# Squares added pairwise on DVE, one scan per item behind an eviction, and SyncE's wait for the lower weights at the chunk's beginning

## The chip, the cores and the metric

The kernel runs as one program on all 8 cores of a Trainium2 chip. Each core has its own engines: TensorE (PE, with its weight load PEld), VectorE (DVE), ScalarE (ACT), GpSimd (POOL) and SyncE (SP, which here only issues DMAs). Engines walk their own instruction lists and wait for each other on semaphores. The metric is the device time of the slowest core in microseconds. The trace shown here is that of core 1, the slowest of the profiled execution.

## The reference, cut to what matters

One decoder layer works on 1024 prompt tokens and on 8 sample sequences of 8 new tokens. The input x (model width 1024) is normalised by its root mean square and projected to queries, keys and values of two groups of eight heads of width 64.

```python
def _rmsnorm(x, g):
    inv = lax.rsqrt(jnp.mean(jnp.square(x32), axis=-1, keepdims=True) + RMS_EPS)
    return (x32 * inv).astype(x.dtype) * g

def _sb_attend(q, k, v, mask, sb_bias):          # stick-breaking heads
    z = einsum(q, k) * hd ** -0.5 + sb_bias
    log_1m = jnp.where(mask, jax.nn.log_sigmoid(-z), 0.0)
    excl = lax.cumsum(log_1m, axis=3, reverse=True) - log_1m
    a = jnp.where(mask, jnp.exp(jax.nn.log_sigmoid(z) + excl), 0.0)
    return einsum(a, v)
```

The second group of heads is a dilated softmax attention with a bias looked up by distance. The sample tokens attend to a paged cache of 4096 past keys and values (stick-breaking) and to a window buffer (dilated). Both groups are normalised, projected back and added to x; then comes a squared-ReLU MLP of width 4096 with a residual, and a last normalisation. New keys and values and the moved window buffers are outputs too.

## The kernel before

Each core holds the keys and values of all 1024 prompt tokens and 8 sample tokens (1032 columns, in three banks of 344) and answers for 128 prompt tokens and one sample sequence (136 columns). `attention_stage` takes the time to about 384 us of the profile; `dense_stage` (output projection, MLP) follows, and the change does not touch it.

The attention stage is built around 24 projection chunks of 128 columns: 8 query chunks, and 16 key and value chunks (chunk numbers 4, 5, 6, 8, 10, 12, 14 and 15 to 23). A key or value chunk has three items, one per bank, and each item two half-items of 12 matmuls 128x344 (L630; the products high·high, high·low and low·high of a split of weights and x into two parts). Items 4 and 5 are interleaved and go through the banks in the order 2, 0, 1. The 96 half-items of these chunks are numbered m = 0 to 95. The class `Plan` writes one list of steps out by hand: `put(m, step)` hangs an attention step behind half-item m, and every engine walks this same list and does its own part of each step. Behind one half-item the steps stand in the order in which they were put, except that a `weigh` goes behind the others.

The steps that matter here:

- **score, weigh, turn** (one pair of heads at a time, `PROMPT_AT[pp]` = start, value, v_in). PE makes the scores in two pieces (L663), ACT gates them (L994, L995). For the stick-breaking pairs 0 to 3, `weigh` is a scan and a multiply on DVE over 128x1024 for one head (`broken`, L1259 and L1262), which wait for the gates of both pieces. PE turns the result (L678, four 128x128) at start + 5 to start + 8. For the dilated pairs 4 to 7, `weigh` is L1270, which needs a bias tile `at_stay`: SP loads it (`load_bias`, L373), POOL pads it (L558).
- **item**: DVE evicts the item's sums from PSUM (L1254 into `at_KT` or `at_VT`). PE may begin an item when the item two before it has been evicted.
- **kturn, sk, dk**: the sample tokens' past keys come through a ring of three buffers by indirect DMA from POOL (L540, first one when DVE has made the row numbers, L1179 and L1183), DVE transposes them (L1302), PE makes the sample scores (L734), ACT gates them, DVE scans them (L1315, L1320; for every second `sk`).
- **pick**: PE looks up the bias table (L879).
- **squares**: ACT squares x into four tiles of 128x688 for each bank, and `add_squares` sums them over the partitions with 8 matmuls of an all-ones matrix per bank (L891). ACT takes the root (L978), DVE its reciprocal (L1170), with which the evictions multiply. `x_low_parts` (L1224, DVE) makes the lower part of x.
- **weights**: SP loads a chunk's weights (`load_weights`, L448) into one of two buffers, ACT takes the upper part (`split`, L951), POOL the lower (`low`, L526). SP may load chunk c + 2 only when the lower part of chunk c is made (`wait_low`). Before, SP does so at the step at which that lower part is made. SP also issues bias loads for the samples (L493), stores of keys and values (L501) and moves of the window (L416), all in one queue in program order.

## Time and profile before

| | |
|---|---|
| time, median of 3 runs | 522.51 us (522.37 to 523.14) |
| profiled execution, its own time | 525.96 us |
| its span, slowest core (core 1) | 524.4 us (cores 519.2 to 524.4) |
| granted TensorE clock, mean of each core | 0.957 to 0.969 |
| PE busy | 472.5 us, 90% of the span |
| DVE, ACT, POOL busy | 192.1, 137.1, 88.5 us |

The profiled execution took 3.4 us longer than the median of the unprofiled runs. Start times in the rows are in microseconds from the span's start; a row's number behind the start is its length, and a bracket at its end tells how long the engine was idle before it and what ended that.

### The profile page before, as it was taken

How to read it: one execution, taken by the hardware profiler on the slowest of the kernel's cores; microseconds unless marked ns; L12 is line 12 of the kernel's file. 1: busy time of each engine (PE TensorE's matmuls, PEld its weight loads, DVE VectorE, ACT ScalarE, POOL GpSimd, SP SyncE). 2: the span in 40 equal slices, each digit the busy share in tenths (PEclk: the TensorE clock that was granted, in tenths of full speed). 3: DMA queues.
4: the chain of work that ended last, by engine and by line, in shares of the span. 5: the costliest groups of instructions: out<-in, count | busy, mean ns of one | idle time of the engine just before them, and what ended most of it. 6: DMA issues, size and time to landing. Idle time of an engine off the chain costs nothing. (4 is left out here: it accounts for less than half of the span.)

```text
span 524.4 us, 11339 instructions; the slowest of 8 cores (519.2 to 524.4 us)
## 1 busy us (share of the span) xinstructions
PE 472.5 (90%) x4294; PEld 429.0 (82%) x4294; DVE 192.1 (37%) x358; ACT 137.1 (26%) x278; POOL 88.5 (17%) x67
## 2 busy tenths in 40 slices
PE   4989996979996989999679997898789999999994
PEld 4978785869886879989559887797589999999994
DVE  3585439346366477233042233540221222200002
ACT  5373550522341443104212232241241000000001
POOL 1012313211330131614241723100000000000000
PEclk9989997988998998999969999998899999999998
DMA  8846552644875428545859585003799999999001
GB/s 227 283 139 195 152 138 73 197 119 129 210 179 167 140 109 162 170 113 156 181 135 222 145 203 122 1 6 81 252 326 342 336 340 346 335 318 343 5 1 43
DMA packets 27067, 93.62 MB, mean 179 GB/s; under 512 B 7077, under 2 KB 10405, under 8 KB 22117
## 3 DMA queue, kind: packets, MB, share of 16 engines
q1 hardware_dynamic: 21512, 75.02, 48.6%
q0 software_dynamic: 4816, 17.58, 11.9%
q8 instruction: 37, 0.61, 0.5%
q10 hardware_dynamic: 688, 0.30, 0.2%
q14 instruction: 14, 0.11, 0.1%
HBM read 91.31 MB, written 10.16 MB: 193 GB/s over the span
## 5 line engine op out<-in xcount | busy, mean ns | idle before, releaser
L630 PE MATMUL both_acc<-pr_x_parts,pr_w_hi 128*128 128x344 f32 x768 | 195.4, 340 | 9.1 <-DVE at_KT L1254 7.2
L630 PEld LDWEIGHTS both_acc<-pr_x_parts,pr_w_hi 128*128 128x128 f32 x768 | 134.8, 196 | 22.0 <-issue 19.8
L630 PE MATMUL both_acc<-pr_x_parts,pr_w_lo 128*128 128x344 f32 x384 | 125.2, 329 | 0.0
L630 PEld LDWEIGHTS both_acc<-pr_x_parts,pr_w_lo 128*128 128x128 f32 x384 | 74.9, 196 | 0.0
L526 POOL TENSOR_TENSOR pr_w_lo<-pr_w_raw,pr_w_hi 128x1024 fp32r<-128x1024 f32 x14 | 35.4, 2529 | 61.4 <-ACT pr_w_hi L951 61.3
L1009 ACT ACTIVATE at_wT<-at_turned 128x512 f32<-128x512 f32 x32 | 19.1, 598 | 97.0 <-PE at_turned L678 97.0
L540 POOL DMA_INDIRECT at_ring<-in_cache_sb_k,pr_k_rows x16 | 16.7, 1043 | 103.3 <-DVE at_kT L1302 67.1
L1629 ACT ACTIVATE de_square<-de_x 128x136 f32<-128x136 f32 x8 | 2.1, 308 | 108.9 <-DVE de_x L1641 108.9
L1603 PE MATMUL de_third<-de_h,de_w 128*128 128x136 f32 x256 | 30.0, 279 | 0.0
L1603 PEld LDWEIGHTS de_third<-de_h,de_w 128*128 128x128 f32 x256 | 29.8, 190 | 0.0
L1254 DVE TENSOR_TENSOR at_VT<-both_acc,pr_root 128x344 f32<-128x344 f32 x24 | 12.3, 511 | 43.3 <-PE both_acc L630 33.7
L1302 DVE STREAM_TRANSPOSE at_kT<-at_ring 128x1024 f32<-128x1024 f32 x21 | 25.9, 1236 | 0.4 <-PE at_sample L734 0.4
L663 PE MATMUL both_scores<-at_KT,at_q 64*128 64x512 f32 x64 | 19.0, 672 | 7.9 <-DVE at_take L1270 7.9
L678 PE MATMUL at_turned<-keep_consts,at_take 128*128 128x128 f32 x128 | 20.7, 287 | 5.7 <-DVE at_take L1262 5.7
L540 POOL DMA_INDIRECT at_ring<-in_cache_sb_v,pr_v_rows x16 | 15.3, 957 | 48.1 <-PE at_sample L795 38.0
L1603 PE MATMUL both_scores<-de_x_gained,de_w 128*128 128x136 f32 x192 | 23.4, 279 | 0.0
L1603 PEld LDWEIGHTS both_scores<-de_x_gained,de_w 128*128 128x128 f32 x192 | 22.8, 190 | 0.0
L678 PEld LDWEIGHTS at_turned<-keep_consts,at_take 128*128 128x128 f32 x128 | 16.6, 148 | 7.3 <-issue 6.7
L951 ACT ACTIVATE pr_w_hi<-pr_w_raw 128x1024 fp32r<-128x1024 f32 x16 | 17.0, 1064 | 17.2 <-PE both_acc L630 12.0
L1259 DVE TENSOR_TENSOR_SCAN at_stay<-at_stay 128x1024 f32<-128x1024 f32 x8 | 18.2, 2274 | 7.6 <-ACT at_stay L995 7.6
L1603 PE MATMUL de_third<-de_x_gained,de_w 128*128 128x136 f32 x160 | 19.5, 279 | 0.0
L558 POOL TENSOR_TENSOR at_stay<-at_stay,pr_pad 128x896 f32<-128x896 f32 x8 | 15.0, 1895 | 26.5 <-DMA at_stay<-by_distance 26.5
(206 smaller groups left out, 621.4 us busy)
## 6 DMA issues: line engine op xcount, KB each, us to landing
de_w<-in_w_rest SPq DMA_DIRECT2D x36, 1024.0 KB, 15.8
pr_w_raw<-in_w_in SPq DMA_DIRECT2D x20, 512.0 KB
at_stay<-by_distance SPq DMA_DIRECT2D x8, 512.0 KB, 9.7
out<-in_win_k SPq DMA_DIRECT2D x8, 510.0 KB
out<-in_win_v SPq DMA_DIRECT2D x8, 510.0 KB
fi_x<-in_x_groups SPq DMA_DIRECT2D x8, 344.0 KB, 16.1
qu_w_query<-in_w_in SPq DMA_DIRECT2D x4, 512.0 KB, 10.4
at_ring<-in_win_k SPq DMA_DIRECT2D x4, 512.0 KB, 4.0
```

What stands on the lines that cost most here:

```text
L526: pool.tensor_tensor(out=t["w_lo"][:, n % 2, :], in0=t["w_raw"][:, (c - KEYS_AT) % 2, :], in1=t["w_hi"][:, n % 2, :].bitcast(F32), op=ALU. ...
L540: pool.indirect_dma_start(u["ring"][:, r % 3, :], None, src, bass.IndirectOffsetOnAxis(ap=rows, axis=0))\
L558: last = pool.tensor_tensor(x, x, t["pad"][:, :], ALU.add)
L630: last = pe.matmul(acc[:, i % 2, 0:BANK], w[:, kc, :], x[:, kc, cols], start=(kc == 0 and part == 0), stop=(kc == KC - 1 and part == 2))
L663: last = pe.matmul(s_ps[:, h, :], u["q"][rows, pp, :], u["KT"][rows, k_slot(pp), cols], start=True, stop=(k == DIL or p == 0))
L678: last = pe.transpose(t_ps[:, b * P:(b + 1) * P], u["take"][:, h, x:x + P], t["ident"])
L951: act.activation(t["w_hi"][:, n % 2, :], t["w_raw"][:, (c - KEYS_AT) % 2, :], ACT.Copy).then_inc(hi_done, 1)
L1009: act.activation(u["wT"][:, h, g * 4:(g + 1) * 4, :], t_ps[:, :].rearrange("p (c q) -> p c q", q=P), ACT.Copy)\
L1254: dve.tensor_tensor(dst, acc[:, i % 2, 0:BANK], root[:, cols], ALU.mult).then_inc(acc_out, 1)
L1259: dve.tensor_tensor_scan(back, back, back, 1.0, ALU.mult, ALU.bypass).then_inc(scanned, 1)
L1302: dve.transpose(u["kT"][:, n % 2, :, :].rearrange("p x (j k) -> p j x k", k=32), u["ring"][:, n % 3, :].rearrange("p (j x d) -> p j x d", ...
L1603: last = pe.matmul(out, w[:, c, k, :], x[:, k0 + k, :], start=(first and k == 0), stop=(last_part and k == KC - 1))
```

## The change

It has four parts.

1. The plan: the starts and values of pairs 1, 2 and 5 move by one to two half-items; the two `weigh` of a stick-breaking pair hang at start + 3 and start + 5 (an item's end, behind its eviction) rather than at start + 2 and start + 4; the sample's `kturn`, `sk`, `dk` and `pick` begin one to two half-items earlier.
2. SP: for each key and value chunk from 4 on, `wait_low(c)` and the load of chunk c + 2 stand at the chunk's beginning rather than at the step at which its lower weights are made.
3. Squares: for the second and third bank DVE adds the four square tiles to one in place (`gather_squares`, three adds of 128x688) and PE sums it with 2 matmuls rather than 8. The first bank keeps its 8.
4. `make_masks` (POOL, four short instructions) and `split_bias` (DVE, short) stand one half-item, and one item, earlier.

```diff
-PROMPT_AT = [(12, 22, 20), (20, 33, 31), (30, 44, 42), (40, 50, 48), (56, 68, 66), (64, 80, 78), (75, 92, 90), (86, 95, 94)]
+PROMPT_AT = [(12, 22, 20), (20, 32, 30), (28, 44, 42), (40, 50, 48), (56, 68, 66), (66, 80, 78), (75, 92, 90), (86, 95, 94)]
...
-                put(start + 2, "weigh", pp, 0)
+                put(start + 3 if k == SB else start + 2, "weigh", pp, 0)
                 if k == SB:
-                    put(start + 4, "weigh", pp, 1)
+                    put(start + 5, "weigh", pp, 1)
...
-        put(5, "kturn", 0)
-        put(7, "kturn", 1)
+        put(4, "kturn", 0)
+        put(6, "kturn", 1)
         for n in range(16 + DU):
-            m = 8 + (46 * n) // (15 + DU)
+            m = 6 + (44 * n) // (15 + DU)
...
-            put(9 + 2 * turn, "pick", turn)
+            put(8 + 2 * turn, "pick", turn)
...
                     c = s[1]
-                    if c in (KEYS_AT, KEYS_AT + 1):
+                    if KEYS_AT <= c and c + 2 < len(chunks) and chunks[c][0] != "q":
                         wait_low(sp, c)
                         load_weights(c + 2)
                     if KEYS_AT + 2 <= c and moves:
                         move_window()
-                if s in low_at and low_at[s] + 2 < len(chunks):
-                    wait_low(sp, low_at[s])
-                    load_weights(low_at[s] + 2)
...
-                for c in range(KC):
-                    pe.wait_ge(squared, n * GROUPS + c // 2 + 1)
-                    last = pe.matmul(sums[n], t["ones"][:, :], x[:, c // 2, c % 2, 0:w], start=(c == 0), stop=(c == KC - 1))
+                if n:
+                    pe.wait_ge(gathered_squares, 3 * n)
+                for c in range(2 if n else KC):
+                    if n == 0:
+                        pe.wait_ge(squared, c // 2 + 1)
+                    last = pe.matmul(sums[n], t["ones"][:, :], x[:, c // 2, c % 2, 0:w], start=(c == 0),
+                                     stop=(c == (1 if n else KC - 1)))
...
+            def gather_squares(n):
+                x = (square, square_late)[n - 1]
+                for i, (to, other) in enumerate(((0, 1), (2, 3), (0, 2))):
+                    if i < 2:
+                        dve.wait_ge(squared, n * GROUPS + other + 1)
+                    else:
+                        dve.wait_ge(gathered_squares, 3 * n - 1)
+                    dve.tensor_tensor(x[:, to, :, :], x[:, to, :, :], x[:, other, :, :], ALU.add).then_inc(gathered_squares, 1)
...
                     x_low_parts(g)
+                    if g in (2 * GROUPS - 1, 3 * GROUPS - 1):
+                        gather_squares(g // GROUPS)
```

Line numbers of the changed kernel are shifted (L1224 is L1226, L1254 is L1265, L1259 and L1262 are L1270 and L1273, L1302 is L1313).

**First phase, DVE.** What stands on DVE from the lower part of the first bank's successor on, before (`at_k_new` and `at_KT` are an item's eviction, `pr_k_rows` and `pr_v_rows` the row numbers of the gathers, `at_kT` the transposed gathered keys):

```order
L1224 SCALAR_TENSOR_TENSOR pr_x_parts<-fi_x,keep_gains,pr_x_parts 128x344 x8
L1248 TENSOR_TENSOR at_k_new<-both_acc,pr_root 128x8
L1254 TENSOR_TENSOR at_KT<-both_acc,pr_root 128x344
L1414 COPY pr_qd<-at_misc 32x4x4x8 x4
L1179 TENSOR_SCALAR pr_k_rows<-fi_pages,keep_consts 32x8 x8
L1183 TENSOR_SCALAR pr_v_rows<-fi_pages,keep_consts 64x16 x2
L1224 SCALAR_TENSOR_TENSOR pr_x_parts<-fi_x,keep_gains,pr_x_parts 128x344 x8
L1170 RECIPROCAL pr_root<-pr_root 128x344
L1254 TENSOR_TENSOR at_KT<-both_acc,pr_root 128x344
L1302 STREAM_TRANSPOSE at_kT<-at_ring 128x2x16x32
```

and in the changed kernel:

```order
L1226 SCALAR_TENSOR_TENSOR pr_x_parts<-fi_x,keep_gains,pr_x_parts 128x344 x8
L1237 TENSOR_TENSOR fi_square<-fi_square 128x688 x3
L1259 TENSOR_TENSOR at_k_new<-both_acc,pr_root 128x8
L1265 TENSOR_TENSOR at_KT<-both_acc,pr_root 128x344
L1425 COPY pr_qd<-at_misc 32x4x4x8 x4
L1181 TENSOR_SCALAR pr_k_rows<-fi_pages,keep_consts 32x8 x8
L1185 TENSOR_SCALAR pr_v_rows<-fi_pages,keep_consts 64x16 x2
L1226 SCALAR_TENSOR_TENSOR pr_x_parts<-fi_x,keep_gains,pr_x_parts 128x344 x8
L1237 TENSOR_TENSOR fi_square_late<-fi_square_late 128x688 x3
L1313 STREAM_TRANSPOSE at_kT<-at_ring 128x2x16x32
```

Three adds of `fi_square` stand ahead of the row numbers, three of `fi_square_late` behind the next x parts, and the first transposition has gone ahead of the reciprocal and of an eviction.

**The `weigh` of pair 1's first head, DVE**, between the copy of an earlier result and the evictions of query chunk 9, before:

```order
L1287 COPY keep_o<-at_o 128x128
L1302 STREAM_TRANSPOSE at_kT<-at_ring 128x2x16x32
L1259 SCALAR_TENSOR_TENSOR at_stay<-at_stay 128x1024
L1262 TENSOR_TENSOR at_take<-at_take,at_stay 128x1024
L1248 TENSOR_TENSOR at_k_new<-both_acc,pr_root 128x8
L1254 TENSOR_TENSOR at_KT<-both_acc,pr_root 128x344
L1234 TENSOR_TENSOR at_q<-both_acc,pr_root 128x128
L1235 TENSOR_TENSOR at_qs<-both_acc,pr_root 128x8
```

and in the changed kernel:

```order
L1298 COPY keep_o<-at_o 128x128
L1313 STREAM_TRANSPOSE at_kT<-at_ring 128x2x16x32
L1259 TENSOR_TENSOR at_k_new<-both_acc,pr_root 128x8
L1265 TENSOR_TENSOR at_KT<-both_acc,pr_root 128x344
L1270 SCALAR_TENSOR_TENSOR at_stay<-at_stay 128x1024
L1273 TENSOR_TENSOR at_take<-at_take,at_stay 128x1024
L1245 TENSOR_TENSOR at_q<-both_acc,pr_root 128x128
L1246 TENSOR_TENSOR at_qs<-both_acc,pr_root 128x8
```

The scan and the multiply have moved behind the eviction of chunk 8's last item (`at_k_new`, `at_KT`).

**The bias tile load of dilated pair 5, SP**, with the stores of chunks 16, 17 and 18 (`out<-at_KT` twice, then `out<-at_VT`) around it, before:

```order
L448 DMA pr_w_raw<-in_w_in 128x1024
L501 DMA out<-at_KT 128x136
L416 DMA out<-in_win_v 16x8160
L448 DMA pr_w_raw<-in_w_in 128x1024
L501 DMA out<-at_KT 128x136
L416 DMA out<-in_win_v 16x8160
L448 DMA pr_w_raw<-in_w_in 128x1024
L373 DMA at_stay<-by_distance 128x1024 x2
L501 DMA out<-at_VT 128x136
```

and in the changed kernel:

```order
L499 DMA out<-at_KT 128x136
L449 DMA pr_w_raw<-in_w_in 128x1024
L417 DMA out<-in_win_v 16x8160
L499 DMA out<-at_KT 128x136
L449 DMA pr_w_raw<-in_w_in 128x1024
L417 DMA out<-in_win_v 16x8160
L374 DMA at_stay<-by_distance 128x1024 x2
L499 DMA out<-at_VT 128x136
L449 DMA pr_w_raw<-in_w_in 128x1024
```

Before, the weight load right ahead of the bias tile is that of chunk 21, which waits for the lower part of chunk 19; in the changed kernel it is that of chunk 20, which waits for the lower part of chunk 18 and stands ahead of the window move, and the load of chunk 21 has gone behind the bias tile.

## Rows read from the trace of the kernel before

**Rows 1.** The page: its head and part 1
```profile
span 524.4 us, 11339 instructions; the slowest of 8 cores (519.2 to 524.4 us)
PE 472.5 (90%) x4294; PEld 429.0 (82%) x4294; DVE 192.1 (37%) x358; ACT 137.1 (26%) x278; POOL 88.5 (17%) x67
```

**Rows 2.** Timeline of PE (start, us, instruction, idle before and releaser)
```profile
84.93 1.08 PE L678 MATMUL at_turned<-keep_consts,at_take 128*128 128x128 f32 x4 [4.76 <-DVE at_take L1262]
...
115.76 0.91 PE L630 MATMUL both_acc<-pr_x_parts,pr_w_hi 128*128 128x344 f32 x2 [3.19 <-DVE at_KT L1254]
...
161.68 0.55 PE L630 MATMUL both_acc<-pr_x_parts,pr_w_hi 128*128 128x344 f32 x2 [3.96 <-DVE at_KT L1254]
...
194.23 0.63 PE L678 MATMUL at_turned<-keep_consts,at_take 128*128 128x128 f32 x4 [0.98 <-DVE at_take L1262]
...
196.07 0.31 PE L734 MATMUL at_sample<-pr_kT_new,pr_qd 128*32 128x8 f32 x16 [1.21 <-DVE at_logit L1364]
...
265.45 2.08 PE L663 MATMUL both_scores<-at_KT,at_q 64*128 64x512 f32 x4 [7.88 <-DVE at_take L1270]
```

**Rows 3.** Windows (stretch, length, PE, PEld, DVE, ACT, POOL, PEclk, DMA, GB/s)
```profile
84.00:92.00 8.00, 7.07 (x60) 6.60 (x61) 7.01 (x9) 0.60 (x1) 2.16 (x1) 0.57 0.29 77
114.00:124.00 10.00, 8.24 (x64) 7.71 (x65) 3.58 (x10) 1.33 (x5) 0.00 (x0) 0.66 0.32 81
160.00:170.00 10.00, 8.32 (x101) 7.62 (x102) 5.51 (x15) 0.99 (x2) 0.00 (x0) 0.83 0.63 185
192.00:202.00 10.00, 7.81 (x70) 7.26 (x70) 9.48 (x16) 1.94 (x6) 0.89 (x2) 0.83 0.41 107
260.00:274.00 14.00, 8.10 (x43) 6.00 (x44) 5.99 (x7) 0.62 (x2) 7.57 (x5) 0.63 0.48 107
```

**Rows 4.** Timeline of PE at the squares of the second bank
```profile
36.45 4.79 PE L891 MATMUL both_scores<-fi_square,keep_ones 128*128 128x344 f32 x16
...
40.82 0.74 PE L630 MATMUL both_acc<-pr_x_parts,pr_w_hi 128*128 128x344 f32 x2
```

**Rows 5.** Window of three half-items of L630 alone
```profile
216.69:222.56 5.87, 5.87 (x36) 5.66 (x36) 1.00 0.63 184
```

**Rows 6.** Timeline of DVE, 78 to 100 us
```profile
78.79 2.35 DVE L1320 TENSOR_TENSOR at_take_s<-at_take_s,at_stay_s 128x256 f32<-128x256 f32 x1
81.07 2.28 DVE L1259 TENSOR_TENSOR_SCAN at_stay<-at_stay 128x1024 f32<-128x1024 f32 x1
83.45 1.23 DVE L1262 TENSOR_TENSOR at_take<-at_take,at_stay 128x1024 f32<-128x1024 f32 x1
...
99.07 0.43 DVE L1320 TENSOR_TENSOR at_take_s<-at_take_s,at_stay_s 128x256 f32<-128x256 f32 x1
```

**Rows 7.** Timeline of DVE, 36 to 48 us
```profile
36.22 2.04 DVE L1224 SCALAR_TENSOR_TENSOR pr_x_parts<-fi_x,keep_gains,pr_x_parts 128x344 fp32r<-128x344 f32 x4
...
47.89 1.23 DVE L1302 STREAM_TRANSPOSE at_kT<-at_ring 128x1024 f32<-128x1024 f32 x1
```

**Rows 8.** Timeline of POOL, three places
```profile
37.08 1.18 POOL L540 DMA_INDIRECT at_ring<-in_cache_sb_k,pr_k_rows  x1 [34.82 <-DVE pr_v_rows L1183]
...
78.47 2.39 POOL L526 TENSOR_TENSOR pr_w_lo<-pr_w_raw,pr_w_hi 128x1024 fp32r<-128x1024 f32 x1 [4.32 <-ACT pr_w_hi L951]
...
260.18 3.73 POOL L558 TENSOR_TENSOR at_stay<-at_stay,pr_pad 128x896 f32<-128x896 f32 x2 [10.06 <-DMA at_stay<-by_distance]
```

**Rows 9.** DMA view of the ring tile's gathers, 30 to 70 us
```profile
DMA to landing us min/median/max: 6.2/7.4/8.5
```

**Rows 10.** Timeline of SP's DMA queue
```profile
162.60 0.52 SPq L448 DMA_DIRECT2D pr_w_raw<-in_w_in  x1
...
238.41 0.34 SPq L501 DMA_DIRECT2D out<-at_KT  x1
...
247.22 1.47 SPq L373 DMA_DIRECT2D at_stay<-by_distance  x2
```

**Rows 11.** Timeline of ACT near 170 us
```profile
169.61 1.06 ACT L951 ACTIVATE pr_w_hi<-pr_w_raw 128x1024 fp32r<-128x1024 f32 x1 [3.44 <-DMA pr_w_raw<-in_w_in]
```

More of the change, by code:

```diff
@@ L247, in attention_stage @@
     x_own, x_in, square, oh, fd = (first[n] for n in ("x_own", "x", "square", "one_hot", "distances"))
+    gathered_squares = sem("gathered_squares")
     own_square, x_edge, x_gained, square_late = (first[n] for n in ("own_square", "x_edge", "x_gained", "square_late"))
@@ L569, in _ @@
                     pool.dma_start(oh[:, :], a["one_hot"]).then_inc(one_hot_in, 16)
-                if s == ("half", KEYS_AT, FIRST_BANKS[2], 0):
+                if s == ("half", KEYS_AT, FIRST_BANKS[1], 1):
                     make_masks()
@@ L1444, in _ @@
                     x_low_parts(g)
-                if s == ("item", KEYS_AT, FIRST_BANKS[2]):
+                    if g in (2 * GROUPS - 1, 3 * GROUPS - 1):
+                        gather_squares(g // GROUPS)
+                if s == ("item", KEYS_AT, FIRST_BANKS[1]):
                     split_bias()
```

## The prediction

> **What bounds the kernel now.** I read the page's head and part 1 first: PE is busy 90% of the span [rows 1], so a saving counts only if it takes PE work away, or PE idle time, or time at a lower granted clock. The timeline of PE then shows where it waits in the attention stage. Six waits are long enough to matter, and DVE ends each of them: 4.76, 3.19, 3.96, 0.98, 1.21 and 7.88 us, 22.0 us in all [rows 2]. The reader should look at the brackets: two waits end with a `weigh` multiply (L1262) that a turn needs, two with an eviction (L1254) that stood behind a `weigh`, one with a sample row (L1364), and the last with the dilated `weigh` (L1270).
>
> The windows over the same places show what a wait costs beyond itself. The granted clock is 0.57, 0.66, 0.83, 0.83 and 0.63 of full there [rows 3], a mix of 2.4 and 1.2 GHz, while a stretch without waits has 1.00 [rows 5]. Time at the half level is twice the missing share times the length: 6.9, 6.8, 3.4, 3.4 and 10.4 us, 30.9 in all. Work done in it takes twice as long, so half of it is lost where PE works. If none of it was idle time that is 15.4 us. The waits lie partly inside these windows (0.9, 1.8, 1.7, 2.2 and 5.5 us, 12.1 in all); if all of that was at the half level it is 9.4. I take 12 us for 22 us of waits: a wait of 1 us costs 1.55.
>
> **The squares.** PE sums the second bank's squares from 36.45 to 40.82, 4.37 us for 8 sums [rows 4], 0.55 each; the third bank takes as much. Six of eight fall away twice: 6.55 us of PE work. DVE gets six adds of 128x688 instead. There is no such row; a two-input operation over 1024 columns took 1.23 us and one over 256 took 0.43 [rows 6], so by a straight line 0.88 each, 2.6 for a chain of three. Bounds are 0.43 and 1.23 each.
>
> The first chain stands ahead of the row numbers of the gathers. Before, these are done when the next x parts begin at 36.22, and POOL issues the first gather at 37.08 [rows 7, 8]. Now the issue comes at about 39.7. Gathers here took 6.2 to 8.5 us to land, median 7.4 [rows 9], so the first lands at 45.9 to 48.2 and its transposition (1.23, [rows 7]) ends at 47.1 to 49.4, 48.3 with the median. Before, the transposition had no wait in front of it at 47.89, and its `sk` came only at m = 8. Now `sk` 0 stands behind m = 6. PE is there early: 36.45, two sums of 0.55, then two half-items of 1.96 (three took 5.87, [rows 5]) make 41.4. PE then waits 48.3 − 41.4 = about 7.0 us, between 5.8 and 8.1. So the saving of 6.55 is spent on a new wait that costs 7.0 × 1.55 = 10.9 with its clock; one more `sk`, some 0.65, is done by then. Sum: −6.55 + 10.9 − 0.65 = +3.6 us, between +1.8 and +5.4.
>
> **The moved `weigh`.** A scan and a multiply take 2.28 + 1.23 = 3.51 us [rows 6]. Where they stood ahead of an eviction PE had to wait for both: that is 3.19 and 3.96. Behind the eviction only the turn needs them, two half-items later, 3.92 us of PE work. What is late next is that turn. First place: eviction 0.5, a transposition 1.23 and 3.51 make 5.24, less 3.92 leaves 1.3; I take 1.5 for the 4.76. Second: the first head now has a query chunk between, but the second head stands behind two short sample scans and an L1320 (0.43). Without the scans that is 0.5 + 0.43 + 3.51 − 3.92 = 0.5; with a whole scan's 2.28 for them it is 2.8. I take 2.1 for the 3.19, nearer the upper end, since the scans also wait for gates. Third: 5.24 less 3.92 and less a turn's matmuls (0.63, [rows 2]) leaves 0.7; I take 0.8 for the 3.96. Fourth, where 0.98 + 1.21 were lost, the row behind the second wait is unmoved: 1.1 remains.
>
> In the first place an L1320 took 2.35 us, where one 20 us later took 0.43 [rows 6]; POOL made a lower weight part from 78.47 to 80.86, just over that time [rows 8]. A multiply that meets such a part can lose up to 1.9 us; each `weigh` moves by less than 3 us against these parts, some into one, some out, so I add nothing. The Trainium skill (SBUF — State Buffer, Who interferes with whom) says that a DVE instruction with both inputs in SBUF shares a read path with a GpSimd instruction that reads SBUF, and that the later of the two is blocked for the whole of the other. The trace agrees: 2.35 against 0.43. By that rule the six adds would be slowed too if POOL read SBUF then. POOL's row before the first gather is one wait of 34.82 us [rows 8], so the first chain has nothing beside it, and by row and rule alike the sum stands.
>
> **SyncE.** The last wait, 7.88, comes from a bias tile. SP stored a chunk at 238.41 and got to the tile's DMA only at 247.22 [rows 10], because it stood at a weight load that waits for POOL's lower part. The tile landed at 260.18, 13 us later, POOL padded it for 3.73 [rows 8], and PE went on at 265.45. Now the load in front of it waits for the lower part of a chunk earlier, long made, so the DMA goes out about 1 us behind the store: 7.7 us earlier. The score that needs it moves two half-items later (start 64 to 66), 3.9 us. Together 11.6 us against 7.88: the wait is gone. The next tile pays: its turn moves two half-items later while the next pair's score does not, so five half-items (9.8 us) and some 4 us of steps between stand against 13 + 3.73 = 16.7, a new wait of 2.8 us, between 0 and 7.
>
> The loads of chunks 8, 10, 12 and 14 now go out at the beginning of the chunk two before, later than before. A load with nothing ahead of it was issued at 162.60 and had landed when ACT began on it at 169.61 [rows 10, 11], at most 7.0. With 1.06 for the upper part and 2.39 for the lower [rows 11, 8] that is 10.5 us. Six half-items (11.8) alone hide it; the query chunk between and the steps hung behind the half-items add, by my estimate, some 6 us, so 7 us are to spare. If that cover went, each us beyond it would cost PE 1.55 at four places.
>
> The masks on POOL and the small bias operations on DVE go a half-item and an item earlier into idle time: nothing, or at most the 1 us that a handful of operations take.
>
> **The sum.** Removed: 22.0 × 1.55 = 34.1. Left or new: (1.5 + 2.1 + 0.8 + 1.1 + 2.8) × 1.55 = 12.9. First phase +3.6. Together −17.6 against the profiled execution: 525.96 becomes 508.4, span 506.8. That execution was 3.4 us above the median of the runs, 522.51, and none of the terms should grow or shrink with that, so the forecast is 522.5 − 17.6 = 505.
>
> **Rivals.**
> A. The squares pay whole: the first gather lands early enough, or PE is late itself, and `sk` 0 waits for nothing. For it: no wait in front of the transposition before. Against: its issue is 2.6 us later and its use about two half-items earlier. Time: 522.5 − 21.2 − 6.6 = 495.
> B. The moved `weigh` only exchange one wait for another of the same size, because the gates of ACT, not the place on DVE, set them; only the bias tile and the first phase count. For it: two of the waits already end with a `weigh` multiply itself, not an eviction. Time: 522.5 − (7.88 − 2.8) × 1.55 + 3.6 = 518.
> C. Slower: the weight loads become the bound. Issued at a chunk's beginning behind bias loads in SP's queue, a load lands late; ACT, which works in order, stands at the upper part, and the gates behind it are late too. It has to eat 17.6 us over four loads at 1.55, 2.8 us each, beyond the 7 us to spare: each would have to land 17 us after issue, where a weight took 7 and the bias tile 13. Time: 524 to 530.
> D. The edits cancel: B holds, the first phase costs its upper 5.4, and the next bias tile's wait is 4.4 rather than 2.8, so that (7.88 − 4.4) × 1.55 = 5.4 is all that is gained: 521.5 to 523.5.
>
> **How the numbers follow.** My forecast has 0.62 (499 to 511), A 0.15, B 0.13, C 0.06, D 0.04. About 0.2%, 1 us, is what a measurement of this kernel can tell from no change. Faster is the forecast, A and B, 0.90; same is D, 0.04; slower is C, 0.06. The range for 8 in 10 runs from 494 (A with its bound) to 517, which leaves out C, D and most of B.
>
> **What would show it.** PE's timeline should show waits of at most about 2 us where 4.76, 3.19 and 3.96 stood, and no 7.88; a wait of 6 to 8 us ended by the first transposition at about 41 us; two sums of squares for the second and third bank; three DVE adds of about 0.9 us each, twice; the bias tile's DMA right behind the window move of its chunk. The clock in windows around the first four places should be near 0.9 or above. I am wrong if PE waits for weights (ACT's upper part behind a DMA) at chunks 8 to 14, if the first transposition does not hold PE, or if the dense stage is not simply shifted.

## The result, and the profile after

The changed kernel took 521.77 us, median of 20 runs, beside 524.47 us of 20 runs of the kernel before: a ratio of 0.9909 with a 95% interval of 0.9879 to 0.9938. Runs over 1.5% above the fastest of their kernel, or with the clock of one die lowered, are left out of this ratio and the later ones but not of the medians: here that is one run before and ten after, nine of them only for their distance from a single run of 514.62 us, and with these nine the means are 524.3 and 521.5 us. Measured again beside its parts the ratio was 0.9897 (0.9863 to 0.9932). It is faster by about 3 to 5 us, where 17.5 were forecast: the direction was right, the size was not, and the range missed it.

The page of the profiled execution, head and part 1, answers to [rows 1]:

```profile
span 517.9 us, 11289 instructions; the slowest of 8 cores (507.3 to 517.9 us)
PE 464.3 (90%) x4270; PEld 424.7 (82%) x4270; DVE 195.7 (38%) x364; ACT 137.1 (26%) x278; POOL 87.7 (17%) x67
```

The slowest core gained 6.5 us (524.4 to 517.9), and the median of the cores fell from 521.6 to 512.1. This pair of executions flatters the change: the one before is among the longer of its kernel, the one after among the shorter. The cores lie 5.2 us apart in the one and 10.6 in the other, but that is in part the pair, too. Over all executions with spans on record (74 before, 32 after) the median distance between the fastest and the slowest core is 9.5 and 13.3 us, and the slowest lies 4.4 and 5.7 us above the median core. So the wider spread takes about 1 us of the gain.

PE's timeline on core 3, the slowest, answers to [rows 2] (start, length, instruction, idle before and what ended it):

```profile
35.69 1.40 PE L892 MATMUL both_scores<-fi_square,keep_ones 128*128 128x344 f32 x4 [0.22 <-DVE fi_square L1237]
...
36.66 0.74 PE L628 MATMUL both_acc<-pr_x_parts,pr_w_hi 128*128 128x344 f32 x2
...
47.02 1.08 PE L732 MATMUL at_sample<-at_kT,pr_qd 128*32 128x64 f32 x32 [6.16 <-DVE at_kT L1313]
...
85.03 0.63 PE L676 MATMUL at_turned<-keep_consts,at_take 128*128 128x128 f32 x4 [3.42 <-DVE at_take L1273]
...
125.09 1.09 PE L676 MATMUL at_turned<-keep_consts,at_take 128*128 128x128 f32 x4 [3.64 <-DVE at_take L1273]
...
153.08 1.09 PE L676 MATMUL at_turned<-keep_consts,at_take 128*128 128x128 f32 x4 [3.50 <-DVE at_take L1273]
...
293.53 1.13 PE L661 MATMUL both_scores<-at_KT,at_q 64*128 64x512 f32 x4 [3.35 <-DVE at_take L1281]
```

Of the six waits of before the bias tile's 7.88 is gone, and a new one of 3.35 stands at the next tile. Three turns wait 3.4 to 3.6 us where 4.76, 3.19 and 3.96 were lost, and the first sample scores wait 6.16 us. The forecast left 15.3 us of waits. Here the waits at these places sum to 20.1; as a mean over the eight cores, all idle brackets between 40 and 310 us taken, to 22.0 after 22.9 before. **PE waits as long as ever; it waits elsewhere.** PE's work has become less: by the two pages it is busy 8.2 us less, where 6.55 were forecast for the sums. The second bank's squares took 4.37 us [rows 4], and now PE's next half-item (36.66) begins 0.97 us behind the first of them (35.69). The experiments show that this saving goes into the new wait at 47.02.

Why a turn still waits 3.4 us is on DVE and POOL. DVE's timeline on core 3 shows the two chains of adds (L1237), the first transposition, and three scans (L1270), two of them slow, with the multiply (L1273) behind the first:

```profile
32.91 2.63 DVE L1237 TENSOR_TENSOR fi_square<-fi_square 128x688 f32<-128x688 f32 x3
...
43.08 2.63 DVE L1237 TENSOR_TENSOR fi_square_late<-fi_square_late 128x688 f32<-128x688 f32 x3
...
45.63 1.24 DVE L1313 STREAM_TRANSPOSE at_kT<-at_ring 128x1024 f32<-128x1024 f32 x1
...
79.54 3.90 DVE L1270 TENSOR_TENSOR_SCAN at_stay<-at_stay 128x1024 f32<-128x1024 f32 x1
...
83.55 1.23 DVE L1273 TENSOR_TENSOR at_take<-at_take,at_stay 128x1024 f32<-128x1024 f32 x1
...
89.37 2.28 DVE L1270 TENSOR_TENSOR_SCAN at_stay<-at_stay 128x1024 f32<-128x1024 f32 x1
...
147.19 4.30 DVE L1270 TENSOR_TENSOR_SCAN at_stay<-at_stay 128x1024 f32<-128x1024 f32 x1
```

and POOL's the first gather and two lower weight parts:

```profile
40.03 1.18 POOL L538 DMA_INDIRECT at_ring<-in_cache_sb_k,pr_k_rows  x1 [37.78 <-DVE pr_v_rows L1185]
...
78.89 2.41 POOL L524 TENSOR_TENSOR pr_w_lo<-pr_w_raw,pr_w_hi 128x1024 fp32r<-128x1024 f32 x1 [0.76 <-ACT pr_w_hi L953]
...
146.96 2.38 POOL L524 TENSOR_TENSOR pr_w_lo<-pr_w_raw,pr_w_hi 128x1024 fp32r<-128x1024 f32 x1 [8.35 <-ACT pr_w_hi L953]
```

A chain of adds took 2.63 us; 2.6 were estimated. A scan takes 2.28 us alone (89.37), as in [rows 6]. The scan at 79.54 took 3.90. POOL's lower part runs from 78.89 to 81.30, and 81.30 + 2.28 is 83.58, where the scan ends at 83.44. The scan at 147.19 took 4.30: the lower part ends at 149.34, and 2.28 later is 151.62, against 151.49. It looks as if each scan stood still until POOL was done. Experiment 4 tests that, and the other cores of this execution show it too. At the third place the scan met POOL on four cores (3.83 to 4.30 us), and PE waited 3.0 to 3.5. On cores 1, 5 and 7 the multiply met it (3.1 to 3.4 us rather than 1.23), and PE waited 3.35 to 3.6. On core 2 POOL began last and was itself the longer one, scan and multiply kept their length, and PE waited 1.45:

```profile
148.26 2.25 DVE L1270 TENSOR_TENSOR_SCAN at_stay<-at_stay 128x1024 f32<-128x1024 f32 x1
150.62 1.23 DVE L1273 TENSOR_TENSOR at_take<-at_take,at_stay 128x1024 f32<-128x1024 f32 x1
```

```profile
150.96 3.14 POOL L524 TENSOR_TENSOR pr_w_lo<-pr_w_raw,pr_w_hi 128x1024 fp32r<-128x1024 f32 x1 [11.28 <-ACT pr_w_hi L953]
```

```profile
152.10 0.63 PE L676 MATMUL at_turned<-keep_consts,at_take 128*128 128x128 f32 x4 [1.45 <-DVE at_take L1273]
```

The second place is another matter. On core 3 the scan at 121.22 has its usual length. DVE first waits for ACT's gates of a sample score and does the sample's scans, and the weigh stands behind them:

```profile
119.64 0.17 DVE L1320 COPY at_stay_s<-at_stay_s 128x2 f32<-128x2 f32 x1 [2.86 <-ACT at_stay_s L1046]
119.91 0.86 DVE L1326 TENSOR_TENSOR_SCAN at_stay_s<-at_stay_s 128x128 f32<-128x128 f32 x2
120.87 0.43 DVE L1331 TENSOR_TENSOR at_take_s<-at_take_s,at_stay_s 128x256 f32<-128x256 f32 x1
121.22 2.29 DVE L1270 TENSOR_TENSOR_SCAN at_stay<-at_stay 128x1024 f32<-128x1024 f32 x1
```

### The profile page after: what moved, and what is told of

Same layout as the page of the kernel before. It is cut to its first block and busy times, and to the rows that moved or that the text cites. A ratio compares the mean times of both kernels' runs of the same rounds, so it can differ in the third digit from the quotient of the medians.

```text
span 517.9 us, 11289 instructions; the slowest of 8 cores (507.3 to 517.9 us)
## 1 busy us (share of the span) xinstructions
PE 464.3 (90%) x4270; PEld 424.7 (82%) x4270; DVE 195.7 (38%) x364; ACT 137.1 (26%) x278; POOL 87.7 (17%) x67
## 5 line engine op out<-in xcount | busy, mean ns | idle before, releaser
L524 POOL TENSOR_TENSOR pr_w_lo<-pr_w_raw,pr_w_hi 128x1024 fp32r<-128x1024 f32 x14 | 34.3, 2453 | 63.2 <-ACT pr_w_hi L953 63.1
L538 POOL DMA_INDIRECT at_ring<-in_cache_sb_k,pr_k_rows x16 | 19.2, 1202 | 94.1 <-DVE at_kT L1313 55.5
L1265 DVE TENSOR_TENSOR at_VT<-both_acc,pr_root 128x344 f32<-128x344 f32 x24 | 12.2, 510 | 56.9 <-PE both_acc L628 47.4
L1313 DVE STREAM_TRANSPOSE at_kT<-at_ring 128x1024 f32<-128x1024 f32 x21 | 26.0, 1236 | 1.9 <-PE at_sample L732 1.8
L953 ACT ACTIVATE pr_w_hi<-pr_w_raw 128x1024 fp32r<-128x1024 f32 x16 | 16.9, 1057 | 25.1 <-DMA pr_w_raw<-in_w_in 17.4
L538 POOL DMA_INDIRECT at_ring<-in_cache_sb_v,pr_v_rows x16 | 15.3, 958 | 48.2 <-PE at_sample L793 29.4
L1270 DVE TENSOR_TENSOR_SCAN at_stay<-at_stay 128x1024 f32<-128x1024 f32 x8 | 21.9, 2737 | 0.1
L732 PEld LDWEIGHTS at_sample<-at_kT,pr_qd 128*32 128x32 f32 x672 | 10.8, 112 | 11.2 <-issue 10.9
## 6 DMA issues: line engine op xcount, KB each, us to landing
de_w<-in_w_rest SPq DMA_DIRECT2D x36, 1024.0 KB, 14.4
fi_x<-in_x_groups SPq DMA_DIRECT2D x8, 344.0 KB, 15.2
```

The costliest lines, as they stand in the source:

```text
L524: pool.tensor_tensor(out=t["w_lo"][:, n % 2, :], in0=t["w_raw"][:, (c - KEYS_AT) % 2, :], in1=t["w_hi"][:, n % 2, :].bitcast(F32), op=ALU. ...
L538: pool.indirect_dma_start(u["ring"][:, r % 3, :], None, src, bass.IndirectOffsetOnAxis(ap=rows, axis=0))\
L953: act.activation(t["w_hi"][:, n % 2, :], t["w_raw"][:, (c - KEYS_AT) % 2, :], ACT.Copy).then_inc(hi_done, 1)
L1265: dve.tensor_tensor(dst, acc[:, i % 2, 0:BANK], root[:, cols], ALU.mult).then_inc(acc_out, 1)
L1270: dve.tensor_tensor_scan(back, back, back, 1.0, ALU.mult, ALU.bypass).then_inc(scanned, 1)
L1313: dve.transpose(u["kT"][:, n % 2, :, :].rearrange("p x (j k) -> p j x k", k=32), u["ring"][:, n % 3, :].rearrange("p (j x d) -> p j x d", ...
```

## The experiments

All ratios are to the kernel before, run on the same chip, from five rounds; 1 to 4 ran on one chip, 5 to 8 on a second, 9 to 12 on a third, 13 to 15 on a fourth. The parts are numbered as in the change: 1 the plan (run with part 4), 2 SyncE, 3 the squares. The waits are those of PE in stretches of its timeline, in us, as means over the eight cores of the profiled execution; those of 2 and 14 were long ones (529.2 and 521.9 us).

| kernel | ratio (95%) | 40 to 60 | 80 to 92 | 110 to 133 | 140 to 165 | 215 to 275 | 275 to 310 |
|---|---|---|---|---|---|---|---|
| before | 1 | 0.0 | 5.0 | 3.2 | 4.0 | 7.8 | 0.3 |
| changed | 0.9909 (0.9879 to 0.9938) | 5.8 | 3.4 | 3.2 | 3.1 | 0.7 | 3.9 |
| 1 plan alone | 0.9843 (0.9810 to 0.9877) | 1.5 | 3.4 | 3.3 | 3.0 | 0.6 | 3.2 |
| 2 SyncE alone | 0.9962 (0.9930 to 0.9994) | 0.0 | 5.1 | 3.4 | 4.3 | 2.9 | 0.1 |
| 3 squares alone | 1.0000 (0.9973 to 1.0027) | 3.9 | 5.2 | 3.2 | 4.0 | 7.2 | 0.0 |
| 4 changed, lower parts held | 0.9856 (0.9820 to 0.9892) | 6.0 | 2.0 | 3.4 | 2.3 | 2.0 | 5.8 |
| 5 changed, again | 0.9897 (0.9863 to 0.9932) | 5.2 | 3.4 | 3.3 | 2.5 | 1.7 | 5.4 |
| 6 plan and SyncE | 0.9913 (0.9874 to 0.9952) | 1.5 | 3.4 | 3.2 | 2.6 | 1.9 | 4.1 |
| 7 plan and squares | 0.9822 (0.9777 to 0.9868) | 5.2 | 3.4 | 3.3 | 3.0 | 0.7 | 3.7 |
| 8 plan, lower parts held | 0.9701 (0.9631 to 0.9772) | 2.0 | 1.9 | 3.4 | 2.0 | 0.5 | 4.1 |
| 9 as 8, weigh first | 0.9711 (0.9671 to 0.9750) | 1.5 | 0.6 | 0.2 | 1.6 | 0.6 | 5.2 |
| 10 changed, SyncE up to chunk 17 | 0.9893 (0.9840 to 0.9946) | 6.2 | 3.4 | 3.2 | 3.0 | 0.6 | 3.8 |
| 11 as 9, squares | 0.9706 (0.9656 to 0.9755) | 5.2 | 0.6 | 0.1 | 1.7 | 0.6 | 4.9 |
| 12 as 9, start 76 | 0.9713 (0.9676 to 0.9749) | 1.5 | 0.6 | 0.0 | 1.7 | 0.5 | 3.9 |
| 13 changed, SyncE from chunk 18 | 0.9951 (0.9914 to 0.9988) | 5.7 | 3.4 | 3.4 | 3.0 | 1.0 | 5.3 |
| 14 as 10, again | 0.9834 (0.9788 to 0.9880) | 5.8 | 3.4 | 3.2 | 2.9 | 0.8 | 4.0 |
| 15 as 7, again | 0.9861 (0.9810 to 0.9912) | 5.8 | 3.4 | 3.2 | 3.0 | 0.5 | 3.2 |

**1 to 3: each part alone.** The edits are the diff's own pieces, each laid on the kernel before.

Plan: 

> The kernel before with the plan's new numbers alone (part 1, with part 4). Theory 1 (the moved weigh exchange one wait for another; what the change gained is squares and the bias tile): PE's waits at the first four places sum to 10 to 11 us, as 3.4, 3.6, 3.5 and up to 1, against 14.1 before; the bias tile's wait is about 4 rather than 7.9, since its score moves two half-items; a wait of 1 to 2 us at the first sample scores. Together 5 us less waiting, time 3 to 6 us below before. Theory 2 (the plan is the whole gain): as far below before as the full change, and no further. Theory 3 (the plan needs the other parts): not below before.

SyncE: 

> The kernel before with SyncE's wait for the lower part at the chunk's beginning alone (part 2). Theory 1 (the bias tile's DMA was held by that wait): the 7.9 us wait shrinks to under 1.5 us, the next tile makes no new one because its turn keeps its place, and the time falls by 7 to 11 us. Theory 2 (weights that land later take it back): PE or ACT wait for weights at chunks 8 to 14, and the time falls by less than 4 us or rises.

Squares: 

> The kernel before with the squares added on DVE alone (part 3). Theory 1 (DVE's two chains of 2.6 us stand ahead of what PE needs next, whatever the sample scores' place): PE saves 6.5 us of sums and waits 4 to 6 us near 44 us, for the second chain, the reciprocal and the eviction behind them; time within 3 us of before. Theory 2 (the wait of the changed kernel came from the sample scores' earlier place alone): no wait over 1 us there, time 5 to 7 us below before.

The plan alone is 8 us below before, faster than the whole change (against 5, on another chip, the intervals overlap a little). That is more than theory 1's 3 to 6 us, and theory 2 had it no further down than the change. It also took the bias tile's wait without SyncE's part (0.6 against 7.8), with the score that needs the tile two half-items later, so theory 1 holds there but for the size: that wait fell further than its 4. SyncE's part alone gave 2 us (0.4%), where theory 1 had 7 to 11; that fits theory 2's less than 4, but not its reason, since PE's rows show no wait for weights on any core. The wait for the tile was 0 to 4.1 us over the eight cores, 2.2 as a mean, where theory 1 had under 1.5: the tile's DMA went out 6.2 us earlier (at 240.7 rather than 246.9, means), but it was 14.4 us from there to POOL's start on the tile rather than 12.4. The squares alone gave nothing, as theory 1 has it. PE waits where they were taken away, as the timeline of that kernel's slowest core shows:

```profile
45.68 2.63 PE L895 MATMUL both_scores<-fi_square_late,keep_ones 128*128 128x344 f32 x4 [3.12 <-DVE fi_square_late L1240]
```

**4 and 8: POOL's lower part held back until the weigh is done.** In 4 on the changed kernel, in 8 on the plan alone:

```diff
                 pool.wait_ge(hi_done, n + 1)
+                if c in (8, 14):
+                    pool.wait_ge(sb_weights, 1 if c == 8 else 5)
```

> The changed kernel, but POOL makes the lower parts of chunks 8 and 14 only when the weigh whose scan they met is done. Theory 1 (a scan with both inputs in SBUF stands still while POOL reads SBUF): the two scans take 2.3 us rather than 3.9 and 4.3, the two waits of PE fall from 3.42 and 3.50 to about 1.8 and 1.5, and the time is 3 to 6 us below the changed kernel's. Theory 2 (the scans were late for another reason, or their length is not POOL's doing): the scans stay near 4 us, the waits too, time within 1.5 us of the changed kernel. Theory 3 (lower parts later hold PE at the chunk's beginning): the waits fall but PE waits for POOL at chunks 8 and 14.

> The plan alone, with POOL's lower parts of chunks 8 and 14 held until the weigh they met is done. Theory 1 (POOL's reads stop the scans): the waits at the first and third place are about 1.8 and 1.5 us, time 2 to 5 us below the plan alone, which ran at 0.984 of before: 0.975 to 0.980. Rival (what is taken there comes back at the next wait): 0.982 to 0.987.

DVE's, POOL's and PE's timelines of kernel 4 at the first place, core 5:

```profile
81.48 2.25 DVE L1272 TENSOR_TENSOR_SCAN at_stay<-at_stay 128x1024 f32<-128x1024 f32 x1
...
83.83 1.23 DVE L1275 TENSOR_TENSOR at_take<-at_take,at_stay 128x1024 f32<-128x1024 f32 x1
```

```profile
85.20 2.37 POOL L526 TENSOR_TENSOR pr_w_lo<-pr_w_raw,pr_w_hi 128x1024 fp32r<-128x1024 f32 x1 [5.13 <-DVE at_take L1275]
```

```profile
85.31 0.63 PE L678 MATMUL at_turned<-keep_consts,at_take 128*128 128x128 f32 x4 [1.76 <-DVE at_take L1275]
```

The scan takes 2.25 us, on every core, the wait falls from 3.42 to 1.76, as the first theory has it, and the part that the prediction estimated at 1.5 comes out. The longest wait of PE for POOL on any core is 0.93 us, near 177 us, so the third theory falls. At the third place the held lower part now meets the second head's scan, which takes 3.4 to 3.7 us and costs PE about 0.8 us more. What this is worth in time is less sure. On the plan the ratio goes from 0.9843 to 0.9701, which is 7 us, more than theory 1's 2 to 5; but 8 rests on three runs, the two are from different chips, and the intervals would also allow 2. Nor do the waits alone account for it: between 40 and 310 us they sum to 16.0 us in 8 and 16.8 in 1, while the mean granted clock between 25 and 400 us is 0.974 against 0.964. On the changed kernel 0.9856 stands against 0.9909 and 0.9897, whose intervals overlap it: 2 to 3 us where theory 1 had 3 to 6, and the waits there sum to 24.3 us against 22.0 and 23.7, as those at the bias tiles grew.

**5 to 7 and 10, 13 to 15: SyncE and the squares beside the plan.**

5: 

> The changed kernel once more, so that it stands beside its parts on the same chip. Theory 1 (the plan is the gain, SyncE's part and the squares give nothing or take some back): 1 to 4 us above the plan with one of the other parts. Rival (the parts add up): below both.

6: 

> Plan and SyncE's part, squares as before (the changed kernel without part 3). Theory 1 (the squares' saving is spent on the wait for the first transposition): PE sums 6.5 us longer, its wait at the first sample scores falls from 6.2 to about 1.4, and the time is 1 to 4 us below the changed kernel's. Rival (the squares pay): 3 to 6 us above the changed kernel's.

7: 

> Plan and squares, SyncE's part as before (the changed kernel without part 2). Theory 1 (the plan alone already took the bias tile's wait, by moving its score two half-items): no wait over 2.5 us near 260 us, the 6.2 us wait near 47 us, time within 2 us of the changed kernel. Rival (SyncE's part took that wait, as predicted): a wait of about 4 us or more near 260 us, and time 3 us or more above the changed kernel's.

Without the squares (6) the first wait falls from 5.2 to 1.5 as theory 1 says, but the time is the same as with them (0.9913 and 0.9897), where it had 1 to 4 us less: the wait eats the squares' 6.5 us of PE work and not more, within these intervals. Without SyncE's part (7) the kernel is 0.75% faster, 4 us, where theory 1 allowed 2; the two intervals just touch. The rival had it slower. Of 5 itself, theory 1 holds against 7 and not against 6, with which the changed kernel is level. So beside the other parts SyncE's costs, and the next runs ask where. In 10 and 14 the new place holds up to chunk 17 only, as this edit has it; in 13 from chunk 18 on only, the other way round:

```diff
-                    if KEYS_AT <= c and c + 2 < len(chunks) and chunks[c][0] != "q":
+                    if KEYS_AT <= c < 18 and chunks[c][0] != "q":
...
+                if s in low_at and 18 <= low_at[s] and low_at[s] + 2 < len(chunks):
+                    wait_low(sp, low_at[s])
+                    load_weights(low_at[s] + 2)
```

10: 

> The changed kernel, but SyncE's wait and weight load keep their old place for chunks from 18 on. Theory 1 (the late weight loads share the DMA engines with bias tile and value gathers that PE waits for): the second bias tile lands in 14 us or less, the waits at 275 to 310 us fall by 1 to 2 us, time at the level of the change without SyncE's part, 0.980 to 0.985 of before. Rival (the early loads, to chunks 8 to 14, are what costs): as the changed kernel, 0.988 to 0.992.

13: 

> The changed kernel with SyncE's new place for chunks from 18 on alone; up to 17 the old one. Theory 1 (late weight loads go out with bias tiles and value gathers): PE's waits at 215 to 310 us sum to 6 us or more as in the changed kernel, against 4.4 without SyncE's part, and the time is at the changed kernel's level, 0.987 to 0.992. Rival (the loads to chunks 8 to 14): as without SyncE's part, 0.980 to 0.985.

14: 

> The changed kernel with SyncE's new place up to chunk 17 alone, once more. Theory 1: as without SyncE's part, 0.980 to 0.985. Rival: at the changed kernel's level, 0.987 to 0.992.

15: 

> The changed kernel with the old place for all chunks, once more, to stand beside the two halves: 0.979 to 0.986 by either theory; above 0.987 would mean that SyncE's part costs nothing and the first difference was chance.

Run 10 alone decided nothing: its interval spans both ranges, and its 3.8 us of waits at 275 to 310 us are those of 7 (3.7) and of the first profile of the changed kernel (3.9) alike. On one chip, 13 is at 0.9951, 14 at 0.9834 and 15 at 0.9861: the late half costs and the early half does not, as the first theory says, though 13 came out above its range. SP's queue in kernel 5, core 2, shows what differs: weights (L449), a window move (L417) and the bias tile (L374) go out within 1.1 us of each other:

```profile
269.45 0.38 SPq L449 DMA_DIRECT2D pr_w_raw<-in_w_in  x1
269.88 0.59 SPq L417 DMA_DIRECT2D out<-in_win_v  x1
270.56 1.91 SPq L374 DMA_DIRECT2D at_stay<-by_distance  x2
```

```profile
287.48 3.73 POOL L556 TENSOR_TENSOR at_stay<-at_stay,pr_pad 128x896 f32<-128x896 f32 x2 [11.07 <-DMA at_stay<-by_distance]
```

and the same places without SyncE's part, kernel 7, core 2, where the window move stands alone ahead of the tile and the weights go out 5.3 us behind it:

```profile
270.17 0.52 SPq L417 DMA_DIRECT2D out<-in_win_v  x1
270.77 1.02 SPq L374 DMA_DIRECT2D at_stay<-by_distance  x2
...
276.12 0.33 SPq L449 DMA_DIRECT2D pr_w_raw<-in_w_in  x1
```

```profile
284.93 3.75 POOL L559 TENSOR_TENSOR at_stay<-at_stay,pr_pad 128x896 f32<-128x896 f32 x2 [7.76 <-DMA at_stay<-by_distance]
```

From the tile's issue to POOL's start it is 16.9 us in the one and 14.2 in the other. The means over the eight cores, for this tile and for the one before it, are:

| kernels | tile of pair 5 | tile of pair 6 |
|---|---|---|
| weight loads from chunk 18 on at the chunk's beginning (changed, 4, 5, 6, 13) | 13.4, 15.9, 15.5, 15.2, 14.9 | 14.0, 16.3, 15.9, 14.4, 15.8 |
| the same loads at the old place (1, 7, 10, 14, 15) | 11.5, 12.2, 11.7, 12.0, 11.7 | 13.8, 14.6, 13.9, 14.5, 13.2 |

The rows part clearly at pair 5's tile, less so at pair 6's. At pair 5's the weights go out 0.8 us ahead of the tile in the lower row too, and there the window move is about 8 us earlier. So a weight load close ahead of a tile does not by itself make it late; with SyncE's part both transfers stand right ahead of it, without it only one. PE's waits between 215 and 310 us sum to 7.1 and 6.3 (kernels 5 and 13) against 4.4 and 3.7 (7 and 15); in the first profile of the changed kernel they sum to only 4.6, and in 14 to 4.7. Those 2 to 3 us, with the clock behind them, are in the size of the cost; that the transfers ahead of the tile are its cause is not shown by a run that moves them alone.

**9, 11 and 12: toward a faster kernel.** In 9 each moved weigh goes ahead of the other steps at its place; in 11 the squares are added too, the second chain behind the first transposition; in 12 the third dilated pair starts at 76.

```diff
-            after[m].sort(key=lambda s: (s[0] in ("weigh", "even")) + 2 * (s[0] == "exp"))
+            after[m].sort(key=lambda s: (s[0] in ("weigh", "even")) + 2 * (s[0] == "exp") - 2 * (s[0] == "weigh" and s[1] < PAIRS))
...
                 elif s[0] == "kturn":
                     turn_keys(s[1])
+                    if s[1] == 0:
+                        gather_squares(2)
```

9: 

> The plan alone with POOL's lower parts held, and each moved weigh the first of the steps at its place, ahead of the sample scans and the transposition there. Theory 1 (at the second place the weigh stands behind sample scans that wait for gates): the wait of 2.9 to 3.6 us there falls under 1.2, that at the first place from 1.8 to under 1, time 2 to 5 us below the plan with the lower parts held (0.970 of before): 0.960 to 0.966. Rival (sample scores then wait for the scans moved behind): new waits of 1 to 3 us at sample scores, 0.968 to 0.974.

11: 

> As the kernel with the weigh first, and with the squares added on DVE, the second chain behind the first transposition. Theory 1 (PE's wait at the first sample scores is that of the transposition behind the second chain): the wait is 2.5 to 4 us rather than 5 to 6, and the squares then give 2 to 4 us beside the same kernel without them. Rival (the gathers' landing holds the transposition): the wait stays over 4.5 us and the squares give nothing.

12: 

> As the kernel with the weigh first, and the scores of the third dilated pair one half-item later (start 76 rather than 75). Theory 1 (its bias tile lands too late, and a later score hides that): the wait for it, near 285 us, falls from about 2 to under 1 us, time 1 to 3 us below. Rival (the next pair's tile or the end of the stage pays): waits after 310 us grow by as much.

In 9 the waits at the first and second place are 0.6 and 0.2, so the steps that stood ahead of the weigh did hold the second. Yet the time is that of 8, in the rival's range. PE is 9 us ahead of kernel 8 when pair 3's scores begin (160.9 against 169.8, means of the cores) and level with it at the output projection (361.1 and 361.0). One of the places where that goes is the new samples' scores, which wait for a logit (L1366) that now stands behind a weigh, as the rival has it for the sample's steps; core 1:

```profile
184.36 0.40 PE L736 MATMUL at_sample<-pr_kT_new,pr_qd 128*32 128x8 f32 x16 [4.35 <-DVE at_logit L1366]
```

```profile
180.41 2.27 DVE L1261 TENSOR_TENSOR_SCAN at_stay<-at_stay 128x1024 f32<-128x1024 f32 x1
...
183.93 0.28 DVE L1366 SCALAR_TENSOR_TENSOR at_logit<-at_sample,pr_bias_s 128x128 f32<-128x128 f32 x1
```

Between 165 and 215 us PE waits 5.2 us in 9, 4.35 of them for this logit, and 2.1 in 8; and the mean granted clock between 170 and 310 us is 0.954 in 9 and 0.989 in 8. In 11 the wait for the first transposition stays at 5.2: DVE's timeline shows that it now waits for the gather itself, and the rival holds.

```profile
40.63 3.99 DVE L1231 SCALAR_TENSOR_TENSOR pr_x_parts<-fi_x,keep_gains,pr_x_parts 128x344 fp32r<-128x344 f32 x8
...
46.47 1.25 DVE L1318 STREAM_TRANSPOSE at_kT<-at_ring 128x1024 f32<-128x1024 f32 x1 [1.84 <-DMA at_ring<-in_cache_sb_k,pr_k_rows]
```

In 12 the wait at 275 to 310 falls by 1.3, those between 310 and 360 us grow by 0.9 (from 7.5 to 8.3), and the time stays, as the rival has it. Kernels 8, 9, 11 and 12 are all about 3% faster than before and 2% faster than the changed kernel; these runs do not rank them.

## Why the prediction was wrong

- **What bounds the kernel: right.** Waits of PE on DVE, and PE's own work, are what moved.
- **The squares: right in the wait, off by 3 us in the sum.** 7.0 us of wait were forecast and 6.16 came (5.8 as a mean). The gather's issue, 39.7 by the sum, was 40.03. The transposition stands right behind the second chain of adds (45.63), without a wait; with that chain out of its way, in 11, it waits for the gather's landing instead, so either holds it. The term was +3.6; alone it measured 0 within 1.4 us (with the sample scores at their old place, so not the same wait), and beside the plan 0 within the intervals (7 and 15 against 1, 5 against 6, 11 against 9).
- **The moved weigh: here it failed.** The step is the sentence that "each `weigh` moves by less than 3 us against these parts, some into one, some out, so I add nothing". On core 3 two scans moved right into POOL's lower part and took 3.90 and 4.30 us rather than 2.28; the waits came out at 3.42 and 3.50 where 1.5 and 0.8 were taken. The rule that was weighed there (the Trainium skill, SBUF — State Buffer, Who interferes with whom) says just this, that the later one is blocked for the whole of the other, and both scans agree with it to 0.15 us. The prediction put the rule to the multiplies and the adds, and not to the scans, which read SBUF with both inputs as well; and it set the multiplies that might lose 1.9 us against others that might gain, where on cores 1, 5 and 7 a multiply did lose 1.9 to 2.1. Held back in 4, POOL left waits nearer to those that had been forecast, 1.8 and 1.4 on core 5.
- **The second place** was taken at 2.1, with bounds 0.5 and 2.8, and was 3.64. The sample scans ahead of the weigh wait for gates of a sample score that PE makes only behind that half-item (2.86 us of waiting on core 3); 9 puts the weigh ahead of them, and the wait is 0.2.
- **SyncE: the mechanism missed its part.** The tile's wait went, but the plan alone takes it (1 and 7). The new wait at the next tile, 2.8 forecast and 3.35 found, was right in size, though the plan alone makes one there too. The sum kept the tile's 13 us from issue to landing; with SyncE's part alone it was 2 us longer to its use, and that is not in the sum. The rival that spoke of loads had them late for their own use at chunks 8 to 14; no profile has a wait of PE for a chunk's weights of more than 1.31 us.
- **The clock and the spread.** 1.55 us for each us of wait counted on waits that fall. In fact their sum hardly fell, and the mean granted clock between 25 and 400 us is 0.94 to 0.96 on every core, before and after. At the first three places the windows of 10 us on core 3 (from 85, 125 and 153 us) have 0.83, 0.70 and 0.73, where 0.9 or above was forecast. What the clock does behind one wait differs from core to core. The windows from the turn at the second place on, on cores 3, 4 and 7 (columns as in [rows 3]), where the waits were 3.64, 2.87 and 2.87:

```profile
core 3 of [0, 1, 2, 3, 4, 5, 6, 7], span 517.9 us
125.09:135.09 10.00, 10.00 (x75) 8.68 (x76) 1.78 (x4) 4.56 (x7) 3.30 (x2) 0.70 0.25 69
core 4 of [0, 1, 2, 3, 4, 5, 6, 7], span 507.3 us
122.36:132.36 10.00, 10.00 (x95) 8.96 (x96) 3.33 (x6) 3.62 (x6) 4.05 (x3) 1.00 0.40 118
core 7 of [0, 1, 2, 3, 4, 5, 6, 7], span 517.2 us
124.89:134.89 10.00, 10.00 (x74) 8.43 (x75) 1.67 (x3) 4.57 (x7) 3.29 (x2) 0.70 0.35 101
```

Core 4 kept the full level of 2.4 GHz and core 7, with the same wait, was at 1.2 GHz for part of the stretch; cores 5 and 6, with 2.88 and 2.87, had 0.83 and 0.85. Why they differ is open.

With the waits of core 3 put into the prediction's own sum, 3.42, 3.64, 3.50 and 3.35 beside the fourth place's 1.1, and 6.16 for the squares, it gives an estimate of −8.5 us rather than −17.6. The profiled pair gave −6.5 for the slowest core and −9.5 for the median one. So the mis-sized waits account for most of the miss there, and the two that met POOL, (1.9 + 2.7) × 1.55 = 7.1 us, are the largest part. The price of 1.55 was not measured by itself: in 4, where POOL was held, the time fell by 2 to 3 us only, not clear of the intervals, and waits elsewhere grew. The rest, down to the 3 to 5 us that the medians and ratios show, was not traced.

Rival B, the moved weigh exchanging one wait for another, is the nearest to what happened, though it named ACT's gates and two of the three places were POOL's; only at the second do gates come in, those of a sample score. Its 518 is about where the ratio puts the time (0.9909 of 522.5 is 517.7). The median, 521.8, lies in D's range, but D's steps are not what happened: the first phase cost about nothing rather than 5.4, and the bias tiles' waits fell.

## What to carry to other kernels

When work is moved on one engine, lay the new time of each moved instruction against what the other engine that shares its memory path does then, instruction by instruction; "some in, some out" is no estimate when the rows give both times. Undo a change in parts before keeping it whole: here one part was worth 8 us by itself, one nothing, and one cost about 4 beside the others. When the time is the slowest of several cores, look at their median too, and at more than one execution: the spread in a single pair was no guide to what the spread cost.

## What the runs showed that was not expected

- A scan on DVE stood still for as long as a POOL operation on SBUF that began before it: 2.28 us became 3.90 and 4.30, the excess being the rest of POOL's operation to 0.15 us. A POOL operation that began while a DVE multiply ran was the longer one instead (3.14 us rather than 2.38, on core 2).
- After the same wait of 2.87 us two cores of one execution were granted 1.00 and 0.70 of the clock over the next 10 us; the cause is open.
- The bias tile of pair 5 took 11.5 to 12.2 us from issue to use with only a weight load issued close ahead of it (five kernels), and 13.4 to 15.9 with a weight load and a window move close ahead (five kernels).
